# Splitting LayerNorm into two steps at a mixer's output and in an embedding stage

**Profiler page.** How to read it: one execution, slowest core, us unless ns; L and a number is a source line. 1 busy time by engine, 2 the same in 40 slices (tenths; PEclk the granted TensorE clock), 3 DMA queues, 4 the chain that set the end, 5 groups by cost and what they waited for, 6 DMA issues and landing times.

```text
span 1702.5 us, 19799 instructions; the slowest of 8 cores (1689.0 to 1702.5 us)
## 1 busy us (share of the span) xinstructions
PE 1462.2 (86%) x7136; PEld 669.1 (39%) x7136; DVE 731.5 (43%) x1224; ACT 408.6 (24%) x574; POOL 90.1 (5%) x168
## 2 busy tenths in 40 slices
PE   4998978867997899997749999976699969999964
PEld 1444434323443344443314444432244434444421
DVE  1686334583357221143551213438625642113437
ACT  2113123111324211123221112321032341112322
POOL 1000000000001000000000000000000000000000
PEclk9999989977999899998879999988799989999977
DMA  8985612203722478401489662031154208660022
GB/s 137 141 159 94 153 37 74 44 1 62 118 50 50 82 126 137 85 5 24 112 192 175 122 108 48 1 100 19 38 99 87 57 25 144 111 114 16 1 67 82
DMA packets 29679, 140.26 MB, mean 82 GB/s; under 512 B 2832, under 2 KB 11024, under 8 KB 18832
## 3 DMA queue, kind: packets, MB, share of 16 engines
q0 software_dynamic: 17696, 106.96, 37.0%
q1 hardware_dynamic: 11888, 32.03, 5.6%
HBM read 235.45 MB, written 10.49 MB: 144 GB/s over the span
## 4 chain that ended last, share of the span: by engine, by line
PE 66%; DVE 20%; issue 5%; DMA 5%; POOL 1%; ACT 1%; DVEq 1%; SPq 0%; POOLq 0%; ACTq 0%
PE psall L476 30%; PE psall L494 17%; DVE arena L845 6%; PE psall L582 4%; PE psall L615 3%; DVE arena L876 3%; DVE arena L863 3%; DMA arena<-x_t 2%; PE psall L532 2%; PE psall L584 2%; PE psall L620 2%; PE psall L624 2%; DVE arena L1078 1%; PE psall L541 1%; DMA arena<-ple_w_in 1%
## 5 line engine op out<-in xcount | busy, mean ns | idle before, releaser
L476 PE MATMUL psall<-arena 128*128 128x512 bf16 x2816 | 619.5, 383 | 50.8 <-DMA arena<-ffn_w_in 22.4
L476 PEld LDWEIGHTS psall<-arena 128*128 128x128 bf16 x2816 | 276.5, 99 | 389.6 <-issue 65.7
L1052 DVE TENSOR_TENSOR arena<-arena,psall 128x512 bf16<-128x512 f32 x176 | 120.9, 687 | 443.4 <-ACT arena L734 426.0
L494 PE MATMUL psall<-arena 128*128 128x512 bf16 x1408 | 309.9, 381 | 0.0
L734 ACT ACTIVATE arena<-psall 128x512 f32<-128x512 f32 x176 | 105.1, 597 | 489.7 <-PE psall L476 445.2
L494 PEld LDWEIGHTS psall<-arena 128*128 128x128 bf16 x1408 | 137.1, 98 | 161.7 <-issue 1.9
L686 ACT ACTIVATE arena<-arena 128x1024 bf16<-128x1024 f32 x64 | 67.6, 1057 | 249.8 <-DVE arena L863 248.0
L863 DVE SCALAR_TENSOR_TENSOR arena<-arena,psall 128x1024 f32<-128x1024 f32 x48 | 58.5, 1219 | 151.7 <-PE psall L494 150.6
L845 DVE TENSOR_TENSOR arena<-arena 128x16 f32<-128x16 f32 (+8 forms) x188 | 98.6, 525 | 20.5 <-ACT arena L729 2.8
L882 DVE SCALAR_TENSOR_TENSOR arena<-arena 128x1024 f32<-128x1024 f32 x64 | 82.2, 1285 | 51.1 <-POOL arena L378 51.1
L459 PE MATMUL psall<-arena 128*128 128x128 bf16 x384 | 32.9, 236 | 71.8 <-ACT arena L691 71.8
(11 more groups left out here) (117 smaller groups left out, 974.0 us busy)
## 6 DMA issues: line engine op xcount, KB each, us to landing
arena<-ffn_w_in POOLq DMA_DIRECT2D x44, 1024.0 KB, 10.6
arena<-ffn_w_out POOLq DMA_DIRECT2D x8, 1536.0 KB, 20.0
arena<-ffn_w_out POOLq DMA_DIRECT2D x8, 1280.0 KB, 17.4
arena<-x SPq DMA_DIRECT2D x16, 512.0 KB, 9.0
arena<-mix_w_g_ssm POOLq DMA_DIRECT2D x8, 1024.0 KB, 9.4
out<-arena SPq DMA_DIRECT2D x16, 512.0 KB, 2.8
arena<-mix_w_g_conv POOLq DMA_DIRECT2D x8, 768.0 KB, 7.3
arena<-x_t POOLq DMA_DIRECT2D x4, 1024.0 KB, 13.1
```

What stands on the lines that cost most here:

```text
L476: ins = pe.matmul(bank(key, h), lhsT=w[:, k, 256 * h + fl * 128:256 * h + fl * 128 + 128], rhs=XT[:, k, th * 512:(th + 1) * 512], start=k ...
L494: ins = pe.matmul(bank(key, h), lhsT=H[:, k, s * 128:(s + 1) * 128], rhs=WOUT[:, k, h * 512:(h + 1) * 512], start=k == 0, stop=k == NF - 1)
L1052: free(dve.tensor_tensor(H[:, f, th * 512:(th + 1) * 512], TMPA[u % 2], bank(key, 1), ALU.mult), key)
```

**Timings so far.**

| what | value |
|---|---|
| median of 3 runs | 1704.73 us (1704.31 to 1704.89) |
| profiled execution, own time | 1703.55 us |
| its span on the slowest core | 1702.5 us (1689.0 to 1702.5 over the cores) |
| PE busy | 1462.2 us (86%) |
| DVE busy | 731.5 us (43%) |
| ACT busy | 408.6 us (24%) |
| POOL busy | 90.1 us (5%) |
| chain that ended last | PE 66%, DVE 20%, issue 5%, DMA 5% |

**Computes.**

```python
x = layer_norm(ALPHA * x + 0.5 * swiglu(x, ffn1_w_in, ffn1_w_out), ln1_g, ln1_b)
mix = token_mixer(x, ...)                      # ends in merged @ w_out
x = layer_norm(ALPHA * x + mix, ln2_g, ln2_b)
x = layer_norm(ALPHA * x + 0.5 * swiglu(x, ffn2_w_in, ffn2_w_out), ln3_g, ln3_b)
e = (p @ ple_w_in) * sigmoid(x @ ple_w_gate)   # embedding stage
x = layer_norm(ALPHA * x + e, ln4_g, ln4_b)
```

**Modification.** LayerNorm is split into `ln_sum` (up to the variance) and `ln_out` (the last step). In the two SwiGLU stages they follow each other as before. At the mixer's output and in the embedding stage the last step of tile s-1 stands behind the sum of tile s, with two buffers for the centred tile, and ScalarE's cast moves likewise. In the embedding stage TensorE and ScalarE take the gate of tile s+1 ahead of the embedding product and the square of tile s, and TensorE waits for p_t and ple_w_in only after the first two gates.

```diff
@@ psum_order
-        out += [(k, m, s) for s in range(8) for k in ("pg", "pe")]
+        out += [("pg", m, 0)]
+        for s in range(8):
+            out += [("pg", m, s + 1)] * (s < 7) + [("pe", m, s)]
@@ buffers
-    T_LN = [view(TO, F32, [1024])] * 3 + [view(R1o + 20 * KB, F32, [1024])]
+    T0 = view(TO, F32, [1024])
+    T_LN = [[T0, T0], [T0, view(R1o + 16 * KB, F32, [1024])], [T0, T0],
+            [view(R1o + 20 * KB, F32, [1024]), view(R1o + 28 * KB, F32, [1024])]]
@@ pe_program, ple
-            pe.wait_ge(s_p, 16 * (m + 1))
-            pe.wait_ge(s_wpi, 16 * (m + 1))
-            for s in range(8):
+
+            def gate(s):
                 wait_freed(pe, ("t", m, 3, s))
                 key = ("pg", m, s)
                 take(key)
...
                 ins.then_inc(s_full, 1)
+
+            gate(0)
+            for s in range(8):
+                if s < 7:
+                    gate(s + 1)
+                if s == 0:
+                    pe.wait_ge(s_p, 16 * (m + 1))
+                    pe.wait_ge(s_wpi, 16 * (m + 1))
                 key = ("pe", m, s)
                 take(key)
@@ act_program, mixer
                 if s > 1:
                     evac_t(m, 2, s - 2)
-                cast(m, 1, s)
+                if s > 0:
+                    cast(m, 1, s - 1)
+            cast(m, 1, 7)
             evac_t(m, 2, 6)
             evac_t(m, 2, 7)
@@ dve_program
-        def ln(m, l, s, src, src_key, scal, eps):
+        def ln_sum(m, l, s, src, src_key, scal, eps):
...
+        def ln_out(m, l, s):
+
+            n = tile_no(m, l, s)
             dve.wait_ge(s_rstd, n + 1)
-            dve.scalar_tensor_tensor(out=X[:, s, :], in0=T_LN[l], scalar=st[:, 5:6], in1=GB[:, 1, :], op0=ALU.mult,
-                                     op1=ALU.add).then_inc(s_y, 1)
+            dve.scalar_tensor_tensor(out=X[:, s, :], in0=T_LN[l][s % 2], scalar=LNS[n % 2][:, 5:6], in1=GB[:, 1, :],
+                                     op0=ALU.mult, op1=ALU.add).then_inc(s_y, 1)
@@ dve_program, ffn
-                ln(m, 2 * st, s, pair(("o", m, st, s)), ("o", m, st, s), 2 * ALPHA, EPS4)
+                ln_sum(m, 2 * st, s, pair(("o", m, st, s)), ("o", m, st, s), 2 * ALPHA, EPS4)
+                ln_out(m, 2 * st, s)
@@ dve_program, mixer
-                ln(m, 1, s, pair(("mo", m, s)), ("mo", m, s), 4 * ALPHA, EPS16)
+                ln_sum(m, 1, s, pair(("mo", m, s)), ("mo", m, s), 4 * ALPHA, EPS16)
+                if s > 0:
+                    ln_out(m, 1, s - 1)
+            ln_out(m, 1, 7)
@@ dve_program, ple
-                ln(m, 3, s, EEp[s % 2], None, ALPHA, EPS1)
+                ln_sum(m, 3, s, EEp[s % 2], None, ALPHA, EPS1)
+                if s > 0:
+                    ln_out(m, 3, s - 1)
+            ln_out(m, 3, 7)
```

More of the change, by code:

```diff
@@ L854, in cp @@
             chain(dve.tensor_copy(o, a))
-        def ln(m, l, s, src, src_key, scal, eps):
+        def ln_sum(m, l, s, src, src_key, scal, eps):
             n = tile_no(m, l, s)
             st = LNS[n % 2]
+            t = T_LN[l][s % 2]
             if l == 0:
@@ L875, in ln @@
                 dve.wait_ge(s_gb, 32 * (n // 8 + 1))
-            chain(dve.scalar_tensor_tensor(out=T_LN[l], in0=X[:, s, :], scalar=st[:, 1:2], in1=GB[:, 0, :], op0=ALU.add,
+            chain(dve.scalar_tensor_tensor(out=t, in0=X[:, s, :], scalar=st[:, 1:2], in1=GB[:, 0, :], op0=ALU.add,
                                            op1=ALU.mult))
```

**Estimate beforehand.** VectorE was taken to set the pace where the change acts. Savings of 10 (mixer) + 12.8 (embedding) + 10 (gates) = 32.8 us, less a little for x_t transfer collisions, gave 1674 us, range 1664 to 1688.

**Outcome.** The kernel now needs 1.6% less time.

The changed kernel takes 1678.73 us (median), against 1704.81 us for the kernel before in the same session: a ratio of 0.9844, with a 95% interval of 0.9824 to 0.9863, or 26 us less. The profiled execution has a span of 1676.8 us on its slowest core, 25.7 us less than before.

The account below looks back on a forecast made before the run.

Parts of the forecast that it names:

- A bound of 25.6 us: Mixer output and embedding, both passes: the next tile's sum removes 0.80 us of power wait on 8 tiles in 4 stages.
- 12.8 forecast: Embedding stages: with no cast there, the split saves the full wait, 6.4 us each, 12.8 us in the sum.
- About 10 us saved at the mixer's output: Two mixer stages: the split saves about 10 us instead of 12.8, as new waits take some back.
- 0.2 to 0.3 us of new wait per tile: Mixer output: later cast and transposes bring the square two tiles on some 0.8 us later, adding this wait.
- 6 and 4 us from the gates ahead: Ahead of the embedding product: two gates run during ple_w_in's transfer, saving 6 us in the first pass, 4 in the second.
- The first pass's gain passes on: First pass's end: x_t's issue follows the seventh tile's earlier power; the gain carries over if landing stays 13.32 us.
- a little: Deduction from the 32.8 us sum for the x_t transfer colliding with others; no separate size given.
- The way to slower: Embedding: TensorE stays at its lower clock, 7.9 us per tile against 6.9, sixteen tiles lose 16 us: 1711 us; slower 0.04.

Follow-up runs that it names:

- the repeated run: The changed kernel itself measured once more, with nothing altered: ratio 0.9874 (0.9827 to 0.9920) to the kernel before.

**Why the time came out as forecast, and the mixer did not.**

Main cause: the kernel became 26 us faster almost wholly in the embedding stage, through two independent parts. The gates that run during the load of ple_w_in bring VectorE's first multiplication 8.6 us earlier in the first pass and 5.5 us in the second. The LayerNorm split, in which the next tile's sum fills VectorE's wait for GpSimd's power, then takes 0.85 us from nearly every tile: 5.3 us until the second x_t load of the first pass is issued, and 6.1 us until the end of the second pass. With the gates moved alone the kernel took 0.9913 of the time before, with the embedding's LayerNorm split alone 0.9943; the gates left the tiles at 6.87 us with their wait, and the split left the first gate waiting for ple_w_in. The mixer's split adds only 1.8 us per pass: with it put back alone the mixer's output stage, from its first product to the next stage's, went from 48.9 and 48.7 us in the two passes back to 50.8 and 50.4, while the ratio went from 0.9844 to 0.9861, within the intervals of both.

The forecast was 1674 us (1664 to 1688), and 1678.73 us was measured. Its points in turn:

- **A bound of 25.6 us from 0.80 us of wait on 32 tiles.** The wait was rightly found, and it did go: 51.1 us of waits for the power became 27.6. In the embedding stage a tile fell from 6.87 to 6.02 us, 11.4 us over both passes as counted above, against 12.8 forecast. The last tile of a stage has no next sum to stand behind and still waits 0.51 us.
- **About 10 us saved at the mixer's output, with 0.2 to 0.3 us of new wait per tile because the square needs the buffer that the transposes read.** This is the term that was mis-sized most, 3.6 us instead of 10, and its reason was the wrong one. With a buffer of its own for the square, ScalarE's sum of squares, that wait was gone and the stage did not shorten (49.2 and 48.9 us). What the forecast left out is TensorE's queue, which runs in program order. The transposes of tile s-2 stand ahead of the output product of tile s+1. Before, the transposes waited for their cast as well, but the product behind them ended with time to spare: one ended at 1357.95 us, and the sum that read it began at 1363.45. Now the last step, and the cast with it, come only after the next tile's sum, so the transposes wait longer, and the output product, which needs nothing from them, ends too late behind them. That closes a loop over two tiles: sum, last step, cast, transposes, output product, next sum, 10.35 us. With the transposes one tile further back in the queue (and the square's own buffer) a tile took 4.69 us instead of 5.18, the stage 44.7 and 44.3 us, and the kernel 0.9805 of the time before. The mixer's split was then worth 6.1 us per pass, more than forecast. About 1.5 of the 4.5 us per pass that this order gave are, by an estimate, TensorE's clock: in the changed kernel TensorE idled for 2.98 us ahead of the first transposes, and at a granted clock of 0.50 these and the product behind them took 1.01 and 4.53 us instead of 0.61 and 3.47.
- **6 and 4 us from the gates ahead,** by which VectorE's first multiplication in the two embedding stages comes earlier. Measured 8.6 and 5.5. The forecast counted the gate product of about 6 us, but the sigmoid behind it was serial too: before, VectorE's first multiplication waited for ple_w_in to land, for a gate, then for ScalarE's table load of 1.28 us and a sigmoid of 1.02 us. The load and the sigmoid now run while TensorE makes the second gate. The Trainium skill, in "ScalarE: Activation LUTs", section "What ACT_TABLE_LOAD costs", gives about 1283 ns for the load itself; the trace agrees, with 1.28 us. The forecast was right that the second gate, not the data, bounds the first embedding product: two gates took 9.2 us, and the product started as they ended.
- **The first pass's gain passes on if x_t, the second pass's input, lands in the same time.** Nearly so: its load was issued 14.4 us earlier but took 15.49 us instead of 13.32, and 2.2 us went there. The forecast had taken off "a little" for it, about 2 us by its sum.
- **The way to slower, TensorE at its lower clock in the embedding stage.** It did not come. In the second pass the granted clock was 0.50 of full speed over the first 4.6 us of the stage's products, and 0.95 from the first embedding product on over 36 us; there a gate took 3.6 us and a product 1.03 us, 4.6 us in a tile of 6.02. The 1711 us of this case also left out the 10 us that the forecast itself gave the gates ahead; with them its own numbers come to 1701 us, which is not slower.

The sum by stages: 3.6 (mixer) + 8.6 + 5.3 - 2.2 (first embedding) + 5.5 + 6.1 (second) = 26.9 us, less 1.2 us that the other stages took longer in this profile, gives the 25.7 us between the two spans. That the total came near the forecast is in part luck: too much was given to the mixer and too little to the gates.

**What to carry to other kernels.**

When a step is moved later on one engine, follow its consumers into the queues of the others: an instruction that waits for it there also holds everything behind it in that queue, needed or not. A pipeline made one tile deeper on VectorE has to be made one tile deeper on TensorE as well; here that was worth 4.5 us per pass, more than twice the mixer's gain without it, though part of it came by TensorE's clock. Work that needs only data already on the chip goes ahead of a wait for a load, together with what hangs on it: with the gate, a table load and a sigmoid left the chain.

**What the runs showed of the hardware.**

GpSimd's power on 128x1 became slower, 963 ns in the mean instead of 550, though it was not changed. In the timeline of the kernel after, it takes 0.56 us beside VectorE's multiplication (L1215, one input in PSUM and one in SBUF), but 1.49 us beside the last step of LayerNorm (L906, two inputs in SBUF):

```profile
1629.61 1.23 DVE L1215 TENSOR_TENSOR arena<-psall,arena 128x1024 f32<-128x1024 f32 x1
1629.75 0.56 POOL L382 TENSOR_TENSOR arena<-arena 128x1 f32<-128x1 f32 x1 [18.06 <-DVE arena L899]
...
1634.83 1.28 DVE L906 SCALAR_TENSOR_TENSOR arena<-arena 128x1024 f32<-128x1024 f32 x1
1635.03 1.49 POOL L382 TENSOR_TENSOR arena<-arena 128x1 f32<-128x1 f32 x1 [4.72 <-DVE arena L899]
```

It ends 0.41 us after VectorE's step in the second case, as if it had been kept out until then. The Trainium skill says in "SBUF — State Buffer", section "SBUF: two separate sides", that a VectorE operation with two SBUF inputs and a GpSimd operation that reads SBUF exclude each other for the whole instruction; the trace agrees, with 0.56 against 1.49 us. For most tiles it cost nothing, since the power is needed only one sum later. At two places it did. In the first pass the second x_t load stands right behind the seventh tile's power in GpSimd's queue: that power ran from 852.41 us for 1.49 us, and the load was issued as it ended, some 0.9 us later than behind a power of 0.55 us. And after the last tile of a stage, where nothing follows, it left 0.51 us of wait. An estimate from these: 0.9 us and three times 0.51 (both mixer stages and the second embedding stage), about 2.5 us that the change gave away.

TensorE's clock entered where it had not mattered. In the changed kernel the mixer's first output product behind transposes took 4.53 us instead of 3.47, after 2.98 us of idle time and at a granted clock of 0.50 in its first part. In the repeated run a second one took 5.16 us, at 0.64 to 0.67 over most of it, and the stage 50.8 us instead of 48.9, because the product lay in the chain. In the kernel before, TensorE idled only 0.33 us ahead of the first transposes, and these took 0.61 us at the full clock.
